# A two-layer backbone with routed experts: router folded behind the output projection, four expert weight units outside the ring

### Which function is being tuned?

```python
x = x + g1 * y                                   # y: output projection of the mixer
h = rmsnorm(x, norm2_g) * (1 + sc2) + sh2        # sh2, sc2, g2: one vector per stream
gp = softmax(h @ gw + gb); g_val, g_idx = top_k(gp, 1)
el = (h @ ew + eb).reshape(B, L, 4, 8)[..., g_idx, :]
e_val, e_idx = top_k(softmax(el), 2)
e_w = e_val / e_val.sum() * g_val
out = sum(e_w[e] * (silu(h @ w1[g][:, e]) * (h @ w3[g][:, e])) @ w2[g][e] for e in e_idx)
x = x + g2 * out
```

### What does the change do?

The router's weights are multiplied by the scale column of the second norm (`scale_router`), its product with the shift column is a row that is added to the bias (`shift_logits`, `keep_shift`, `shift_to_rows`, `add_bias`), and the logits are taken from the transposed `res` itself; the root of the mean square multiplies them afterwards. The columns are read from the stored modulation rows with an element stride, four loads per layer (`second_norm_columns`). The even layer splits the router product over both halves of the array. The last tile of h2 is written inside the routing. Units 12 to 15 of group 0 go to `hT` and two pieces of the arena, each pair once its place is free.

```diff
+AHEAD_UNITS = (12, 13, 14, 15)
+MOE_UNITS = 3 * EXPERTS - len(AHEAD_UNITS)
+def ring_place(m):
+    return m if m < AHEAD_UNITS[0] else m - len(AHEAD_UNITS)
...
-U_WIN_O = U_MOE0 + 3 * EXPERTS
+U_WIN_O = U_MOE0 + MOE_UNITS
...
+        def ahead_unit(i):
+            return (hT[:, 0:4, :].rearrange("p k n -> p (k n)"), hT[:, 4:8, :].rearrange("p k n -> p (k n)"),
+                    A(A_SL, UNIT), A(A_YS, UNIT))[i]
...
-                        room(sp, n)
+                        ahead = g == 0 and m in AHEAD_UNITS
+                        if ahead:
+                            if m == 12:
+                                done(sp, job("logits", layer))
+                            elif m == 14:
+                                done(sp, job("table", layer))
+                                sp.wait_ge(s_addr, layer + 1)
+                            landed = s_ahead[m - 12]
+                        else:
+                            n = u0 + ring_place(3 * PER_GROUP * g + m)
+                            room(sp, n)
+                            landed = arrived_s[n % RING]
...
+            def second_norm_columns(layer):
+                for q in (3, 4):
+                    a = 6 * layer + q
+                    pool.wait_ge(s_stored[a % 2], stored_value[a])
+                    for s in range(2):
+                        pool.dma_start(mod2T[:, layer, q - 3, :, s], mod_rows_d[a, s].rearrange("(k p) -> p k", p=P),
+                                       allow_slow_non_contiguous=True).then_inc(s_columns, 16)
...
             def experts(layer):
                 nt = TILES[layer]
-                done(pool, job("rT", layer, nt - 1, 1))
                 pool.wait_ge(s_h2_out, 64 if layer == 0 else 96)
...
+            second_norm_columns(0)
             scale_and_shift(0)
...
             broadcast(gate_rows, 8, s_gate)
+            second_norm_columns(1)
             router_weights(1)
...
+                if layer == 0:
+                    squares(0, 1)
+                    roots(0, 2)
+                    squares(2)
+                    roots(2, 3)
+                    rows_out(0, (0, 1))
+                    squares(3)
+                    for t in range(1, 4):
+                        rows_out(t)
+                    roots(3, 4)
+                else:
+                    squares(0)
+                    roots(0, 1)
+                    rows_out(0, (0, 1))
+                    squares(1)
+                    rows_out(1)
+                    roots(1, 2)
...
                 for g in range(GROUPS):
+                    if g == 0:
+                        done(act, job("w13", layer, 0, 0, PACKS[layer] // 2 - 1))
...
+            def shift_logits(layer):
+                n = job("shift", layer)
+                begin(pe, n)
+                pe.wait_ge(s_columns, 64 * (layer + 1))
+                pe.wait_ge(s_rw, 64 * (layer + 1))
+                for s in range(2 if layer == 0 else 1):
+                    ins = product(n, bank(n)[0:1, 36 * s:36 * s + 36],
+                                  [(mod2T[:, layer, 0, k, s:s + 1], rw[:, k, :]) for k in range(KC)], mark=False)
+                ins.then_inc(full_s[n % BANKS], 1)
+            def shift_to_rows(layer):
+                n = job("bias", layer)
+                begin(pe, n)
+                taken(pe, job("shift", layer))
+                product(n, bank(n)[:, 0:72 if layer == 0 else 36], [(const("ones")[0:1, :], shift_row(layer))])
+            def turn_mixed(layer, t):
+                pe.wait_ge(s_mixed, 4 * layer + t + 1)
...
+                        turn(n, bank(n)[:, k * P:(k + 1) * P], res[:, t, at:at + P], P, k == 3)
...
+            shift_logits(0)
             for i in range(8):
                 project_out(i)
+                if i == 1:
+                    shift_to_rows(0)
+            for t in range(4):
+                turn_mixed(0, t)
+            pe.wait_ge(s_scaled, 1)
+            for part, tiles in enumerate((range(2), [2], [3])):
...
+                for k in range(0, KC, 2):
+                    for i in range(2):
+                        ins = pe.matmul(bank(n)[64 * i:64 * i + 64, cols], scaled_router(0, tiles[0] // 2)[:, k + i, :],
+                                        hT[:, k + i, cols], start=k == 0, stop=k == KC - 2)
...
-                        pe.wait_ge(s_h2, (0 if layer == 0 else 4) + t + 1)
...
+            shift_logits(1)
             pe.wait_ge(s_ry_low, 2)
...
+            shift_to_rows(1)
+            for t in range(2):
+                turn_mixed(1, t)
+            logits(1, range(2))
             route(1)
...
+            def scale_router(layer):
+                dve.wait_ge(s_rw, 64 * (layer + 1))
+                dve.wait_ge(s_columns, 64 * (layer + 1))
...
+                    ins = tt(scaled_router(layer, s)[:, :, 0:36], rw[:, :, :],
+                             mod2T[:, layer, 1, :, s:s + 1].to_broadcast([P, KC, 36]), ALU.mult)
...
-                tt(logit, bank(n)[:, 0:64 * nt].rearrange("p (t c) -> p t c", c=64)[:, :, 0:36],
-                   rb[:, :].unsqueeze(1).to_broadcast([P, nt, 36]), ALU.add).then_inc(free_s[n % BANKS], 1)
+                for t in range(nt):
+                    ins = stt(logit[:, t, :], bank(n)[:, 64 * t:64 * t + 36], stat[:, 2, t:t + 1],
+                              router_bias(layer, t // 2), ALU.mult, ALU.add)
...
                 tt(member, first, second, ALU.add).then_inc(s_members, 1)
+                modulated(layer, nt - 1)
```

More of the change, by code:

```diff
@@ L165, in plan_jobs @@
     add("pv", ITEMS // 4 - 1)
+    add("shift", 0)
     for i in range(8):
         add("wo", 0, i // 2, i % 2)
-    def experts(layer):
[L170 to L175, removed]
+        if i == 1:
+            add("bias", 0)
+    for t in range(4):
+        for half in range(2):
+            add("rT", 0, t, half)
+    for part in range(3):
+        add("logitsT", part)
+    add("logits", 0)
+    def experts(layer):
         add("ranks", layer)
@@ L227, in plan_jobs @@
             add("ryT", h, t)
+    add("shift", 1)
+    add("bias", 1)
+    for t in range(2):
+        for half in range(2):
+            add("rT", 1, t, half)
+    add("logits", 1)
     experts(1)
@@ L265 @@
 A_SQUARES = 13312
-A_LOGITS = 8192
+A_ROUTER, A_HALF_LOGITS = (8192, 9728), 10240
 A_HOT, A_VALUED = 9216, 10240
@@ L383, in backbone @@
         s_read = sem("first_weights_read")
+        s_ahead = [sem(f"ahead_weights_in{i}") for i in range(len(AHEAD_UNITS))]
         s_y_in, s_comb = [sem(f"expert_rows_in{t}") for t in range(4)], sem("tile_combined")
@@ L476, in room, with moe_unit, moe_arrived @@
             elif was >= U_MOE1:
-                experts_read(eng, 1, was - U_MOE1)
+                experts_read(eng, 1, unit_at(was - U_MOE1))
             elif U_MOE0 <= was < U_WIN_O:
-                experts_read(eng, 0, was - U_MOE0)
+                experts_read(eng, 0, unit_at(was - U_MOE0))
             elif was >= 0:
                 done(eng, last_reader(was))
+        def ahead_unit(i):
+            return (hT[:, 0:4, :].rearrange("p k n -> p (k n)"), hT[:, 4:8, :].rearrange("p k n -> p (k n)"),
+                    A(A_SL, UNIT), A(A_YS, UNIT))[i]
+        def moe_unit(layer, m):
+            if m in AHEAD_UNITS:
+                return ahead_unit(AHEAD_UNITS.index(m))
+            return unit((U_MOE0, U_MOE1)[layer] + ring_place(m))
+        def moe_arrived(eng, layer, m):
+            if m in AHEAD_UNITS:
+                eng.wait_ge(s_ahead[AHEAD_UNITS.index(m)], 16 * (layer + 1))
+            else:
+                arrived(eng, (U_MOE0, U_MOE1)[layer] + ring_place(m))
         def pack_number(layer, g, p):
@@ L520, in norm_place, with scaled_router, router_bias, shift_row @@
             return A_XN1[t % 2] if layer else A_XN + (t % 2) * D
+        def scaled_router(layer, s):
+            return A(A_ROUTER[layer] + 512 * s, KC, 64 if layer == 0 else 36)
+        def router_bias(layer, s):
+            return A(A_ROUTER[layer] + (1024 if layer == 0 else 288) + 36 * s, 36)
+        def shift_row(layer):
+            return A(A_ROUTER[layer] + (1096 if layer == 0 else 324), 72)[0:1, 0:72 if layer == 0 else 36]
+        both_halves = A(A_ROUTER[0] + 1168, 36)
+        half_logits = A(A_HALF_LOGITS, 4 * P)
         def ret_gate(h):
@@ L590, in moe_stream @@
                                              ).then_inc(s_h2_out, 16)
-                        room(sp, n)
+                        ahead = g == 0 and m in AHEAD_UNITS
[10 more added lines that the diff above has]
+                            landed = arrived_s[n % RING]
+                        to = moe_unit(layer, 3 * PER_GROUP * g + m)
                         if m < 2 * KC:
                             k, w = divmod(m, 2)
-                            sp.dma_start(unit(n), (moe_w1, moe_w3)[w][layer, g, k * P:(k + 1) * P, :]
-                                         ).then_inc(arrived_s[n % RING], 16)
```

(125 more changed lines are left out.)

19 lines of the change are left out of this document (8 added, 11 removed).

### Where does the old version spend its time?

One profiled execution on the slowest core, in us unless ns is written; L12 is line 12 of the kernel. 1 busy time (PEld: TensorE's weight loads), 2 busy tenths in 40 slices (PEclk: granted clock), 3 DMA queues, 4 the chain that ended last, 5 costly groups with the idle time before them and its releaser, 6 DMA issues.

```text
span 1239.9 us, 14606 instructions
## 1 busy us (share of the span) xinstructions
PE 960.6 (77%) x6112; PEld 619.4 (50%) x6112; DVE 376.7 (30%) x668; ACT 289.9 (23%) x446; POOL 147.8 (12%) x164
## 2 busy tenths in 40 slices
PE   4799998889859887777358999999986656655640
PEld 2577775444447443434147887878775422212210
DVE  2642135542541010100386624242625210100003
ACT  4411224421111010100262443434511010100002
POOL 2301013100030202010113020202100100000000
PEclk9799999999979999999868999999998686767776
DMA  9937778990539999999760614242575599999973
GB/s 343 314 118 277 275 277 305 406 390 18 186 119 418 418 421 419 421 420 421 265 223 26 204 53 151 70 134 97 178 285 227 193 424 419 421 421 421 420 293 126
DMA packets 89596, 341.39 MB, mean 275 GB/s; under 512 B 10876, under 2 KB 35960, under 8 KB 63288
## 3 DMA queue, kind: packets, MB, share of 16 engines
q1 hardware_dynamic: 78024, 314.86, 64.8%
q0 software_dynamic: 11504, 25.56, 6.3%
HBM read 336.02 MB, written 16.94 MB: 285 GB/s over the span
## 4 chain that ended last, share of the span: by engine, by line
PE 54%; DMA 33%; DVE 7%; SPq 2%; ACT 2%; issue 2%; POOLq 0%; POOL 0%; DVEq 0%; ACTq 0%
PE bank L1187 39%; DMA ring<-in_moe_w_dram 30%; PE bank L1490 4%; PE bank L1516 3%; PE bank L1216 3%; PE bank L1193 3%; DMA ring<-in_ada_w_dram 1%; DMA arena<-y_d 1%; SPq L540 1%; PE bank L1350 1%; DVE stat L1712 1%; DMA arena<-h_d,gidx 1%; SPq L594 1%; ACT arena L900 1%; DMA y_d<-arena,sidx 0%
## 5 line engine op out<-in xcount | busy, mean ns | idle before, releaser
L1490 PE MATMUL bank<-ring,arena 128*64 128x256 f32 (+1 forms) x2048 | 212.2, 445 | 78.7 <-DMA ring<-in_moe_w_dram 76.6
L1490 PEld LDWEIGHTS bank<-ring,arena 128*64 128x64 f32 (+1 forms) x2048 | 109.9, 136 | 180.8 <-DMA ring<-in_moe_w_dram 126.0
L1516 PE MATMUL bank<-ring,arena 128*64 128x512 f32 (+1 forms) x512 | 103.6, 724 | 56.9 <-DMA ring<-in_moe_w_dram 56.9
L1187 PE MATMUL bank<-ring_parts,hT_parts 128*128 128x512 f32 x352 | 128.5, 395 | 3.1 <-DVE arena_parts L2163 3.1
L1187 PE MATMUL bank<-hT_parts,ring_parts 128*128 128x512 f32 (+1 forms) x288 | 107.3, 373 | 0.0
L1781 DVE TENSOR_TENSOR ring_parts<-ring,ring_parts 128x2048 fp32r<-128x2048 f32 x36 | 81.1, 2289 | 51.5 <-ACT ring_parts L923 51.5
L1187 PE MATMUL bank<-bc_gate_parts,ring_parts 128*128 128x512 f32 (+1 forms) x288 | 90.7, 383 | 7.7 <-DVE hT_parts L1772 5.2
L923 ACT ACTIVATE ring_parts<-ring 128x2048 fp32r<-128x2048 f32 x44 | 81.9, 1904 | 57.0 <-DMA ring<-in_w_in_e_dram 45.4
L1187 PE MATMUL bank<-ring_parts,arena_parts 128*128 128x512 f32 x288 | 94.5, 392 | 0.0
L2063 DVE TENSOR_TENSOR arena<-bank,arena 128x512 f32<-128x512 f32 x12 | 8.3, 692 | 281.4 <-PE bank L1490 281.4
L1516 PEld LDWEIGHTS bank<-ring,arena 128*64 128x64 f32 (+1 forms) x512 | 31.7, 143 | 123.0 <-issue 122.6
(11 more groups left out here) (203 smaller groups left out, 1046.8 us busy)
## 6 DMA issues: line engine op xcount, KB each, us to landing
ring<-in_moe_w_dram SPq DMA_DIRECT2D x192, 1024.0 KB, 26.7
ring<-in_ada_w_dram SPq DMA_DIRECT2D x48, 1024.0 KB, 15.9
ring<-in_w_in_o_dram SPq DMA_DIRECT2D x24, 1024.0 KB, 7.9
ring<-in_w_in_e_dram SPq DMA_DIRECT2D x12, 1024.0 KB, 15.5
ring<-in_w_out_o_dram SPq DMA_DIRECT2D x8, 1024.0 KB, 5.6
arena<-y_d SPq DMA_DIRECT2D x6, 1024.0 KB, 8.3
ring<-in_w_out_e_dram SPq DMA_DIRECT2D x4, 1024.0 KB, 18.0
arena<-mod_rows_d POOLq DMA_DIRECT2D x4, 1024.0 KB, 8.6
```

What stands on the lines that cost most here:

```text
L1187: ins = pe.matmul(where, stationary, moving, start=(start and i == 0), stop=(last and i == len(pairs) - 1))
L1490: ins = pe.matmul(bank(n)[S * i:S * (i + 1), c:c + HIDDEN], A(A_XGT + p * D + k * P + S * i, S), unit(u0 + 2 * k + w)[:, HIDDEN * e:HIDDEN ...
L1516: ins = pe.matmul(bank(n)[S * i:S * (i + 1), :], A(A_HIDT + p * 256 + k * P + S * i, S), unit(u0 + 2 * KC + per * p + i)[:, D * k + 512 * ...
```

### How fast was the old version?

| | us |
|---|---|
| median of 3 runs | 1239.72 (1238.49 to 1240.25) |
| profiled execution, its own time | 1241.57 |
| its span in the profile | 1239.9 |
| busy: TensorE products / weight loads | 960.6 / 619.4 |
| busy: VectorE / ScalarE / GpSimd | 376.7 / 289.9 / 147.8 |
| chain that ended last: TensorE / DMA / VectorE | 54% / 33% / 7% of the span |

### What did the forecast say?

The weight stream, about 420 GB/s, was taken to set the pace in both expert stages; 1239.7 less 20 us for shorter streams and 3 us for earlier restarts gave about 1217 us, range 1207 to 1230.

### Faster or slower?

The edit saved 1.1% of the run time.

The changed kernel takes 1226.44 us (median of 4 runs, 1224.84 to 1228.98), beside 1239.99 us (1238.49 to 1242.71) for the kernel before: ratio 0.989, 95% interval 0.9869 to 0.9911, a gain of 13.6 us. The span of the profiled execution is 1223.2 us, its own time 1224.84 us.

The account below looks back on a forecast made before the run.

Parts of the forecast that it names:

- Four units save 10 us per layer: Expert weight stream: four units loaded in idle DMA time leave 80 rather than 84 at restart, 10 us per layer, 20 in all.
- The logits come 4 us sooner in the even layer: Even-layer routing: transposes no longer wait for the modulated rows, so logits, at 341.6 us before, come about 4 us sooner.
- The shift product ahead of the projection: Even layer, before the output projection: its 32 instructions cost at most 3.8 us, at 0.12 us each.
- They come 8 us sooner in the odd layer: Odd-layer routing: the shift product falls into a wait of TensorE and the logits come about 8 us sooner.
- One tile of h2 inside the routing costs 1 to 2 us: Routing: one modulated tile, two passes of 1.28 us, moves in and delays the table by 1 to 2 us.
- The gathers share the DMA with the late two units: Row gathers before the stream restarts: 2 MB more on the DMA beside them, costing up to 5 us.
- net 1 us sooner in the even layer, 2 us in the odd: Restart of the weight stream, after all leads and delays: gain left at 1 us even, 2 us odd.
- The 4-byte columns could hold up both projections: Before both output projections: four column loads in a row take 35 us; if twice as slow, near 1277 us; slower given 0.08.

### Why the time fell by 13.6 us and not by 23

The main cause of the gain is the shorter weight stream. Both expert stages run at the pace of one DMA queue, about 420 GB/s, and four of the 96 units of each stage now come in ahead of it: two (12 and 13, the early two) where the DMA used to move 1 GB/s, two (14 and 15, the late two) beside the gathers of rows. From its restart to its last unit the stream takes 226.5 in place of 234.7 us in the even layer and 216.5 in place of 226.3 us in the odd one, 18.0 us together. With these units alone, on the old router, the kernel took 1230.35 us beside 1240.18 us; with the folded router alone 1236.26 us.

Point by point, as the prediction had it:

- *Four units save 10 us per layer.* Right in kind, 8.2 and 9.8 us in size. In the even layer the queue fell to 334 GB/s for 15 us when the w2 products of group 0 began, beside 420 before, some 3 us. There the queue waited for slots of the ring that only these products free (one wait of 14.8 us, beside 7.8 us before): with four units elsewhere, the twelve slots were all refilled (units 16 to 27) before these products had freed the slot of unit 16, the next one needed. This was read from the traces and not tested by itself. With two units outside, the even stream was 228.5 us long, 6.2 us shorter, more than the 5 us of two units. With the late two held until the gathers had landed, the wait was again 14.8 us but the rate stayed at 411 to 423 GB/s; there the late two themselves came in later and gave the queue more to move, which fits. The even stage was then no shorter than with two units outside.
- *The logits come 4 us sooner in the even layer.* They came 7.7 us sooner, counted from the end of the projection. The shift product ahead of the projection, priced at up to 3.8 us, took 1.2 us, and from the start of the attention the projection ended no later for it.
- *They come 8 us sooner in the odd layer.* This step failed, and it is the largest miss. They came 3.4 us sooner. Before, only the second tile's product with the router weights, 1.91 us, stood behind the last transposes; now both tiles' products stand there. The product of the transposed rows with 36 router columns took 6.88 us, 32 instructions of 0.215 us, with the weight loads busy for 6.74 us of it: the 128 x 128 block of rows is now the stationary side, so a narrow product costs as much as its load. It ran at a granted clock of 0.50 of full, the level of 1.2 GHz. The first tile's half of it stands behind the second tile's transposes by program order. This was seen in the trace, not tried otherwise, and how much of it is the clock's stays open.
- *One tile of h2 inside the routing costs 1 to 2 us.* Nearly as forecast: from the logits to the gather the lead fell from 7.7 to 6.1 us in the even layer and from 3.4 to 1.2 us in the odd one. Left out was that the early two units stand in the queue behind the store of this tile: they were issued 9.1 and 8.2 us after the logits, and what that costs was not measured.
- *The gathers share the DMA with the late two units (14 and 15, issued when the table of rows is done), up to 5 us; net 1 us sooner in the even layer, 2 us in the odd.* The mechanism was right and the net failed. From the first gather's issue to the restart of the stream it took 18.2 and 17.1 us in place of 12.0 and 12.0: 6.2 and 5.0 us lost, the full price, and in the even layer 1.2 us more. With that price the even layer's own terms, 4 us less 1 to 2 less 5, give a loss of 2 to 3 us and not a gain of 1; it came out at 0.0 by luck, as the logits led by more than forecast. In the odd layer the terms do give the 2 us, but with the smaller lead of the logits the restart came 3.8 us later than before. With the late two units held until the gathers had landed, the stretch was 12.9 and 12.5 us and the kernel took 1221.19 us; with only the early two units outside the ring, 12.7 and 12.2 us and 1225.03 us, no worse than with four. So the late two, loaded beside the gathers, were worth nothing that can be told.
- *The 4-byte columns could hold up both projections.* They did not: each load landed within 10.4 us of its issue, and no engine waited.

The sum as it came out: 8.2 + 9.8 from the streams, 0.0 and -3.8 from the restarts, 14.2 us; the last w2 products of the odd layer took 6.6 in place of 5.3 us, and small terms, not followed up, make up the rest. Against the forecast gain of 20 + 1 + 2 us, 2.0 us are missing in the units, 1.0 us at the even restart and 5.8 us at the odd one, of which the smaller lead of the logits is 4.6 us. The time lies inside the range given, near its upper end.

The Trainium skill, "DMA: Bandwidth & Descriptors", section "Queues, rings and completion order", says that each DMA engine goes round robin between the queues that have work for it, a packet at a time. By that rule a small urgent transfer gets no precedence for having been issued first. The trace agrees as far as it goes: 2 MB of weights issued 0.7 us after the first gather, on another queue, moved the first transposes from 3.5 to 7.3 us behind the gather's issue. It shows the delay and not the order of the packets.

The Trainium skill, "TensorE: Matmul & The Clock Gate", section "LDWEIGHTS (loading the stationary operand)", says that a weight load's time goes by its columns alone. The trace agrees in direction only: loads of one column for the even layer's shift product took 0.087 us each, those of 128 columns in the projection that followed 0.19 us, both at a granted clock of 1.00; at 0.50, in the odd router product, loads of 128 columns took 0.333 us each, overlapping, one every 0.215 us.

### What carries over to other kernels?

Bulk loads moved into an idle stretch pay by what they take out of a stream that is bound by its queue, but ask first what short transfer the critical path makes in that stretch: here two of four units gained nothing beside the gathers. Once they waited for them, the kernel was 3.8 us faster by the medians than without these two (the ranges of the runs overlap by 0.4 us), and of the two expert stages only the odd one was shorter. Count a lead where it reaches the stage that sets the pace: the even layer's logits came 7.7 us sooner and the weight stream restarted 0.0 us sooner. Add leads and delays up layer by layer, each delay at its full price. And when a product is turned around so that the wide side becomes the stationary one, price it by the weight loads.

### What did the runs show of the hardware?

- Two loads of 1 MB on the queue of SyncE, issued 0.7 us after the first of the gathers, doubled the time from the first gather's issue to the first transposes of its rows, from 3.5 to 7.3 us. In the odd layer they pushed the second gather's from 5.7 to 10.7 us while units 12 and 13 were still arriving, and to 9.2 us in the kernel with the old router, where these had landed.
- A column of 1024 elements of 4 bytes each, read with a stride from memory, took 0.88 to 1.06 us of GpSimd to issue and 6.3 to 10.4 us to land, about the 8.7 us of a router load in pieces of 16 bytes.
- A float32 product of 128 x 128 stationary rows with 36 columns took 0.215 us per instruction at 1.2 GHz, beside 0.225 us for one with 36 stationary and 128 moving columns at the same granted clock of 0.50 (the first odd router product of the kernel before, 16 in 3.60 us; the second, at 1.00, took 1.91 us for 16).
